# Latent attention: query features by one product with a table, and a pair's value products in one visit

### What does this kernel compute?

```python
def mla_mixer(q_a, kv_a, k_rope_raw, q_a_norm_g, w_uq, kv_a_norm_g, w_ukv, q_norm_g, k_norm_g, cos, sin):
    q = (rms_norm(q_a, q_a_norm_g) @ w_uq).reshape(b, l, MLA_HEADS, MLA_QK_DIM)
    kv = (rms_norm(kv_a, kv_a_norm_g) @ w_ukv).reshape(b, l, MLA_HEADS, MLA_NOPE + MLA_V_DIM)
    k_nope, v = jnp.split(kv, [MLA_NOPE], axis=-1)
    k_rope = jnp.broadcast_to(k_rope_raw[:, :, None, :], (b, l, MLA_HEADS, MLA_ROPE))
    k = jnp.concatenate([k_nope, k_rope], axis=-1)
    q = rms_norm(q, q_norm_g)
    k = rms_norm(k, k_norm_g)
    q = jnp.concatenate([q[..., :MLA_NOPE], apply_rope(q[..., MLA_NOPE:], cos, sin)], axis=-1)
    k = jnp.concatenate([k[..., :MLA_NOPE], apply_rope(k[..., MLA_NOPE:], cos, sin)], axis=-1)
    return blocked_causal_attention(q, k, v)   # softmax(q k^T / sqrt(96)) v
```

### What does the change do?

The query features of a head (gain, cosine and sine of the rotated part, and the sum of the two rotated terms) were four VectorE instructions and left 96 rows, packed so that the two heads' rows fit a zeroed 128-row tile. Now the table `trig` holds gain, cosine and sine for all 128 rows, one product writes all rows of `q_s`, and the rotated key part stands twice in `k_s`, so that the logits matmul adds the two terms. The turned probabilities lie in one tile, ordered so that all query blocks of one key block are neighbours. A pair's value products are one visit, at the first step of the next pair and ahead of its turn: for each key block and head one matmul over all later queries (widths 512, 384, 256, 128) in place of one for each pair of blocks. The last pair has two visits.

```diff
--- before.py
+++ after.py
@@ -478,9 +478,13 @@
 
         v_tok = at("v_tok", 104, [P, NT, XH * VD])
         o_raw = at("o_raw", 120, [P, KD, S])
-        probs_x = at("probs_x", 186, [P, 4, S])
-        turned_x = [[at(f"turned_x{s}{ti}", kb, [P, (ti + 1) * P]) for ti, kb in enumerate(kbs)]
-                    for s, kbs in enumerate(((49.5, 201, 198, 194), (55.5, 48.5, 199.5, 196)))]
+        probs_x = [at(f"probs_x{i}", kb, [P, w]) for i, (kb, w) in
+                   enumerate(((48.5, 3 * P), (190, 3 * P), (186, S), (188, S)))]
+        turned_x = at("turned_x", 192, [P, 20, P])
+
+        def turned_block(s, j, ti):
+
+            return 16 - 4 * j + ti if s else 3 * j + ti
         gm = at("gm", 170, [P, KD, S])
         q_s = at("q_s", 56, [P, 4, S])
         k_s = at("k_s", 64, [P, 4, S])
@@ -1353,21 +1357,22 @@
                 if n:
                     pe.wait_ge(x_turned_out, n)
                 for j in range(ti + 1):
-                    mm = pe.transpose(bank[6][:, j * P:(j + 1) * P], probs_x[:, n % 4, j * P:(j + 1) * P], ident[:, :])
+                    k = ti - j if h % 2 else j
+                    mm = pe.transpose(bank[6][:, k * P:(k + 1) * P], probs_x[n % 4][:, j * P:(j + 1) * P], ident[:, :])
                 mm.then_inc(x_turn, 1)
 
-            def pair_values(p, half):
-
-                pe.wait_ge(x_turned_out, 8 * p + 4 * half + 4)
-                if p and not half:
+            def pair_values(p, first, end):
+
+                pe.wait_ge(x_turned_out, 8 * p + 2 * end)
+                if p and not first:
                     pe.wait_ge(x_out, p)
-                for ti in (2 * half, 2 * half + 1):
-                    for j in range(ti + 1):
-                        for s in range(2):
-                            h = 2 * p + s
-                            mm = pe.matmul(bank[7][64 * s:64 * s + 64, ti * P:(ti + 1) * P],
-                                           v_tok[:, j, h * VD:(h + 1) * VD], turned_x[s][ti][:, j * P:(j + 1) * P],
-                                           start=(j == 0), stop=(j == ti))
+                for j in range(end):
+                    q = max(j, first)
+                    for s in range(2):
+                        h, b = 2 * p + s, turned_block(s, j, q)
+                        mm = pe.matmul(bank[7][64 * s:64 * s + 64, q * P:end * P], v_tok[:, j, h * VD:(h + 1) * VD],
+                                       turned_x[:, b:b + end - q, :].rearrange("p a b -> p (a b)"), start=(j == 0),
+                                       stop=(j == end - 1))
                 mm.then_inc(x_sum, 1)
 
             def of_kn(k):
@@ -1421,12 +1426,14 @@
                 if more and i == 2:
                     key_sums(p + 1)
                     query_sums(2 * p + 3)
+                if p and i == 0:
+                    pair_values(p - 1, 0, NT)
+                if not more and i == 6:
+                    pair_values(p, 0, NT - 1)
                 head_turn(n)
                 if last:
                     column_tile(st["mix_gate"][2 * p + 1], of_u2, part=(i, i + 1))
-                if n and n % 4 == 0:
-                    pair_values((n - 4) // 8, (n - 4) // 4 % 2)
-            pair_values(XH // 2 - 1, 1)
+            pair_values(XH // 2 - 1, NT - 1, NT)
 
 
             column_tiles(st["mla_out"], lambda k: (o_hi[k][:, :], o_lo[k][:, :]), n_lo["o"] - KD, pair=True)
@@ -2050,15 +2057,17 @@
                 h, ti = heads[n]
                 W = (ti + 1) * P
                 act.wait_ge(x_max, n + 1)
-                act.activation(probs_x[:, n % 4, 0:W], probs_x[:, n % 4, 0:W], ACT.Exp, bias=x_cols[:, 1, n:n + 1],
+                act.activation(probs_x[n % 4][:, 0:W], probs_x[n % 4][:, 0:W], ACT.Exp, bias=x_cols[:, 1, n:n + 1],
                                scale=-1.0, accum_out=x_cols[:, 2, n:n + 1]).then_inc(x_probs, 1)
 
             def head_turned(n):
                 h, ti = heads[n]
                 act.wait_ge(x_turn, n + 1)
                 if n >= 8:
-                    act.wait_ge(x_sum, n // 4 - 1)
-                act.copy(turned_x[h % 2][ti][:, :], bank[6][:, 0:(ti + 1) * P]).then_inc(x_turned_out, 1)
+                    act.wait_ge(x_sum, n // 8)
+                first, step = (turned_block(1, ti, ti), 4) if h % 2 else (ti, 3)
+                act.copy(turned_x[:, first:first + step * ti + 1:step, :],
+                         bank[6][:, 0:(ti + 1) * P].rearrange("p (a b) -> p a b", b=P)).then_inc(x_turned_out, 1)
 
             def values_out(half):
                 rows_out(st["v"][4 * half:4 * half + 4], lambda i: v_tok[:, i, half * S:(half + 1) * S])
@@ -2107,7 +2116,7 @@
             mix_gate(XH - 1)
             for i in range(4, KD - 1):
                 act.activation(o_hi[i][:, :], o_raw[:, i, :], ACT.Copy).then_inc(hi_ready, 1)
-            act.wait_ge(x_sum, XH)
+            act.wait_ge(x_sum, XH // 2 + 1)
             act.activation(o_hi[KD - 1][:, :], bank[7][:, :], ACT.Copy).then_inc(hi_ready, 1)
             after(st["mix_gate"][XH - 1])
             act.dma_start(r_back[:, :], r_dram).then_inc(h_back, 16)
@@ -2795,23 +2804,17 @@
             link(dve.scalar_tensor_tensor(rope[64:96, :], small2[64:96, :], k_gain[64:96, 1:2], trig[64:96, :],
                                           ALU.mult, ALU.mult))
             link(dve.tensor_tensor(rope[64:96, :], rope[64:96, :], rope_2[64:96, :], ALU.add))
+            link(dve.tensor_copy(rope[96:P, :], rope[64:96, :]))
+            link(dve.memset(trig[0:64, :], 1.0))
+            link(dve.tensor_scalar(trig[:, :], trig[:, :], gain("q_g", 0, P), None, ALU.mult))
             link(dve.memset(sq_q[QK:P, :], 0.0))
 
             dve.sem_inc(latent_consts, 1)
 
-            def query_features(h, part):
-
-                b, r0 = bank[1], 64 * (h % 2)
-                if part == 0:
-                    dve.wait_ge(head_sq, 3 * (h // 2) + (3 if h % 2 else 1))
-                    dve.tensor_scalar(q_s[r0:r0 + 64, h % 4, :], b[0:64, :], gain("q_g", 0, 64), None, ALU.mult)
-                    link(dve.scalar_tensor_tensor(rope[96:P, :], b[96:P, :], gain("q_g", 96, P), trig[96:P, :], ALU.mult,
-                                                  ALU.mult))
-                else:
-                    link(dve.scalar_tensor_tensor(b[64:96, :], b[64:96, :], gain("q_g", 64, 96), trig[64:96, :],
-                                                  ALU.mult, ALU.mult))
-                    r1 = 32 if h % 2 else 64
-                    free(dve.tensor_tensor(q_s[r1:r1 + 32, h % 4, :], b[64:96, :], rope[96:P, :], ALU.add))
+            def query_features(h):
+
+                dve.wait_ge(head_sq, 3 * (h // 2) + (3 if h % 2 else 1))
+                free(dve.tensor_tensor(q_s[:, h % 4, :], bank[1][:, :], trig[:, :], ALU.mult))
 
             def head_roots(p):
 
@@ -2845,11 +2848,11 @@
 
             def head_keys(h):
 
-                r0, r1 = (64, 32) if h % 2 else (0, 64)
+                r0 = 64 * (h % 2)
                 dve.wait_ge(rk_spread, h // 2 + 1)
                 dve.wait_ge(act_freed, st["head_k"][h // 2]["freed"][1])
-                dve.tensor_tensor(k_s[r0:r0 + 64, h % 4, :], k_raw[r0:r0 + 64, :], bank[2][r0:r0 + 64, :], ALU.mult)
-                dve.tensor_tensor(k_s[r1:r1 + 32, h % 4, :], rope[64:96, :], bank[2][r0:r0 + 32, :],
+                dve.tensor_tensor(k_s[0:64, h % 4, :], k_raw[r0:r0 + 64, :], bank[2][r0:r0 + 64, :], ALU.mult)
+                dve.tensor_tensor(k_s[64:P, h % 4, :], rope[64:P, :], bank[2][r0:r0 + 64, :],
                                   ALU.mult).then_inc(k_ready, 1)
 
             def head_max(n):
@@ -2859,7 +2862,7 @@
                 if n >= 4:
                     dve.wait_ge(x_turn, n - 3)
                 dve.wait_ge(x_logits, n + 1)
-                dve.tensor_tensor_reduce(out=probs_x[:, n % 4, 0:W], in0=bank[3 + n % 3][:, 0:W],
+                dve.tensor_tensor_reduce(out=probs_x[n % 4][:, 0:W], in0=bank[3 + n % 3][:, 0:W],
                                          in1=mask_x[:, S - W:S], scale=r_qk[:, h // 2 % 2, q:q + 1], scalar=3e38,
                                          op0=ALU.add, op1=ALU.min, accum_out=x_cols[:, 1, n:n + 1]).then_inc(x_max, 1)
 
@@ -2868,7 +2871,7 @@
                 W = (heads[n][1] + 1) * P
                 dve.wait_ge(x_probs, n + 1)
                 link(dve.reciprocal(x_cols[:, 3, n:n + 1], x_cols[:, 2, n:n + 1]))
-                dve.tensor_scalar(probs_x[:, n % 4, 0:W], probs_x[:, n % 4, 0:W], x_cols[:, 3, n:n + 1], 0.5,
+                dve.tensor_scalar(probs_x[n % 4][:, 0:W], probs_x[n % 4][:, 0:W], x_cols[:, 3, n:n + 1], 0.5,
                                   ALU.mult, ALU.mult).then_inc(x_scaled, 1)
 
             def values_out(half):
@@ -2888,18 +2891,11 @@
                 ins = dve.tensor_scalar(k_gain[r:r + 64, 0:1], gain("k_g", 0, 64), ROOT_SCALE, None, ALU.mult)
             link(ins)
             dve.sem_inc(latent_consts, 1)
-            for x in (q_s, k_s):
-                for h in range(4):
```

(19 more changed lines are left out.)

### What did one profiled run look like?

One profiled execution on the slowest core, in us unless ns is written; L12 is line 12 of the kernel. 1 busy time (PEld: TensorE's weight loads), 2 busy tenths in 40 slices (PEclk: granted clock), 3 DMA queues, 4 the chain that ended last, 5 costly groups with the idle time before them and its releaser, 6 DMA issues.

```text
span 1612.4 us, 22129 instructions
## 1 busy us (share of the span) xinstructions
PE 1590.4 (99%) x7779; PEld 1264.7 (78%) x7779; DVE 1046.4 (65%) x1684; ACT 742.1 (46%) x1287; POOL 661.0 (41%) x307
## 2 busy tenths in 40 slices
PE   7999999999999999999999999999999999999999
PEld 6688767777888888777778877777788888888887
DVE  6699586677436877777775078878586765566100
ACT  5423465565345555555553255454534443434220
POOL 4344563333454245244464332222254354444442
PEclk9999999999999999999999999999999999999999
DMA  6243322214333135211123322121333233333331
GB/s 213 79 118 95 89 79 66 66 53 143 92 105 105 53 113 166 78 54 53 53 62 95 91 69 63 53 66 53 112 97 100 79 105 93 102 91 103 93 98 59
DMA packets 40364, 143.39 MB, mean 89 GB/s; under 512 B 4494, under 2 KB 5166, under 8 KB 39894
## 3 DMA queue, kind: packets, MB, share of 16 engines
q1 hardware_dynamic: 37600, 131.96, 27.3%
q10 hardware_dynamic: 2678, 10.27, 1.9%
HBM read 137.63 MB, written 4.58 MB: 88 GB/s over the span
## 4 chain that ended last, share of the span: by engine, by line
PE 84%; issue 9%; DVE 3%; POOL 3%; ACT 1%; DMA 0%; POOLq 0%; DVEq 0%; ACTq 0%
PE bank L800 18%; PE bank L802 18%; PE bank L801 18%; PE bank L1463 4%; PE bank L1462 4%; PE bank L1461 4%; POOL w_lo L660 2%; PE bank L1347 2%; PE bank L851 1%; PE bank L852 1%; PE bank L853 1%; PE bank L1368 1%; PE bank L1356 1%; PE bank L1254 1%; PE bank L1260 1%
## 5 line engine op out<-in xcount | busy, mean ns | idle before, releaser
L660 POOL TENSOR_TENSOR w_lo<-w_raw,w_hi 128x1024 fp32r<-128x1024 f32 x241 | 592.7, 2463 | 915.7 <-ACT w_hi L1491 778.4
L800 PE MATMUL bank<-u_hi,w_hi 128*128 128x512 f32 x768 | 323.6, 421 | 0.8 <-ACT gm L2046 0.8
L1491 ACT ACTIVATE w_hi<-w_raw 128x1024 fp32r<-128x1024 f32 x197 | 207.3, 1056 | 210.5 <-PE bank L802 169.2
L802 PE MATMUL bank<-u_hi,w_lo 128*128 128x512 f32 x768 | 300.6, 391 | 0.0
L801 PE MATMUL bank<-u_lo,w_hi 128*128 128x512 f32 x768 | 299.7, 390 | 0.0
L800 PEld LDWEIGHTS bank<-u_hi,w_hi 128*128 128x128 f32 x768 | 144.5, 188 | 43.1 <-issue 13.5
L802 PEld LDWEIGHTS bank<-u_hi,w_lo 128*128 128x128 f32 x768 | 144.1, 188 | 31.4
L801 PEld LDWEIGHTS bank<-u_lo,w_hi 128*128 128x128 f32 x768 | 144.7, 188 | 30.4 <-issue 2.4
L1461 PE MATMUL bank<-u_hi,w_hi 128*128 128x512 f32 x288 | 112.0, 389 | 0.0
L1462 PE MATMUL bank<-u_lo,w_hi 128*128 128x512 f32 x288 | 112.0, 389 | 0.0
L1463 PE MATMUL bank<-u_hi,w_lo 128*128 128x512 f32 x288 | 112.0, 389 | 0.0
(11 more groups left out here) (486 smaller groups left out, 3416.0 us busy)
## 6 DMA issues: line engine op xcount, KB each, us to landing
w_raw<-weights SPq DMA_DIRECT2D x243, 512.0 KB, 3.6
xt<-x_t SPq DMA_DIRECT2D x8, 256.0 KB, 6.3
hank<-bias_dram ACTq DMA_DIRECT2D x8, 256.0 KB, 4.7
xt<-x_t ACTq DMA_DIRECT2D x1, 2048.0 KB, 8.9
h_dram<-h_res ACTq DMA_DIRECT2D x1, 2048.0 KB, 7.7
h_res<-h_dram ACTq DMA_DIRECT2D x1, 2048.0 KB, 7.4
out<-h_res SPq DMA_DIRECT2D x8, 256.0 KB
p_val<-p_t ACTq DMA_DIRECT2D x1, 512.0 KB, 11.1
```

Of the source, the lines that this page charges most:

```text
L660: pool.tensor_tensor(w_lo[:, j, :], w_raw[:, j, :], w_hi[:, j, :].bitcast(F32), ALU.subtract).then_inc(w_lo_ready, 1)
L800: pe.matmul(o, hi, xh, start=(i == 0), stop=False)
L802: mm = pe.matmul(o, lo, xh, start=False, stop=(i == n - 1))
L1491: act.activation(w_hi[:, c % RING, :], w_raw[:, c % RING, :], ACT.Copy).then_inc(w_hi_ready, 1)
```

### What were the times without the change?

| | |
|---|---|
| time, median of 3 (us) | 1613.94 (1613.84 to 1614.01) |
| the profiled execution: time, span (us) | 1614.17, 1612.4 |
| TensorE matmul busy | 1590.4 us, 99% |
| VectorE busy | 1046.4 us, 65% |
| ScalarE busy | 742.1 us, 46% |
| share of the chain that ended last: TensorE | 84% |
| attention stage (of the change) | about 945 to 1165 us |
| TensorE busy, 997 to 1024 us (about one pair) | 26.64 of 27.00 us |
| VectorE busy, 997 to 1024 us | 22.37 of 27.00 us |
| granted TensorE clock there | 1.00 |

### Faster or slower?

New time over old: 1.0018, so close to no change.

The changed kernel takes 1616.76 us (median of 21 runs, 1616.59 to 1618.33), the kernel before 1614.00 us beside it (median of 21, of which one stray run took 2684.54 us): ratio 1.0018, 95% interval 1.0012 to 1.0024, so 2.8 us slower. The profiled execution after took 1618.30 us, 1.5 us above the median, at a mean granted clock of 0.999; before it was 1614.17 us at 1.000. What follows is therefore read from distances inside the attention stage, where the granted clock is 1.00 in both.

The account below looks back on a forecast made before the run. TensorE was taken to set the end, about 28 us a pair of heads. Terms: -3.5 (spread wait) - 0.7 (one visit) + 3 (key wait) - 1 (smaller waits) = -2.2 us, giving 1611.8 us, range 1608.6 to 1613.9.

Parts of the forecast that it names:

- The outcome held likeliest: Whole kernel: time within 0.2% of the kernel before, chance 0.63; faster by more 0.31, slower 0.06.
- TensorE's wait for the inverse key roots: Before the spread: one product replacing four passes starts the roots earlier, removing 0.5 us seven times, 3.5 us.
- a wait of nearly 0.5 us for the second head's keys: Second head's logits, due at 1023.9 without the early visit, wait for keys finished at 1024.37; seven times, about 3 us.
- The rest of the 0.8 us would be kept: Between spread and next logits: of the early visit's 0.8 us, only nearly 0.5 us was counted as returning.
- One visit saves at best 0.23 us: Value products: one opening saved in each of eight pairs, at best 1.8 us; uncovered longer products may offset; counted 0.7 us.
- Some 1 us from smaller waits on VectorE: Smaller waits on VectorE that its shorter queue removes: some 1 us gained.
- The way to the slower side: Value products: a pair's 2.4 us becomes over 4 us, some 14 us in eight pairs, near 1626 us; slower 0.06.

### Why was the prediction wrong?

The main cause of the slowdown: the early value visit, 0.81 us a pair, stood where TensorE would otherwise have waited for other engines. The changed kernel moved it to the first step of the next pair, where TensorE has nothing to wait for: that stretch became 0.53 us longer, the old place only 0.13 us shorter. With the wide products put back into two visits at the old places, and nothing else changed, the kernel took 1612.64 us instead of 1616.76 us.

The visit stood in the shadow of a chain that starts when TensorE turns (transposes) the probabilities of step 4: ScalarE copies the turned block and makes the high part of a weight chunk (1.06 us), GpSimd makes the low part (2.38 us), VectorE's scaling of 512 probabilities ends only 0.28 us after GpSimd, and TensorE's turn of step 6 needs it. The trace of the kernel before holds the same chain (timeline; its first two rows belong to the gate bank, below):

```profile
1019.12 0.68 ACT L2046 ACTIVATE gm<-bank,half_b 128x512 f32<-128x512 f32 x1
...
1019.99 0.48 PE L800 MATMUL bank<-u_hi,w_hi 128*128 128x512 f32 x1
...
1021.46 0.49 PE L1356 MATMUL bank<-squares_f,probs_x 128*128 128x128 f32 x3
...
1022.36 1.06 ACT L1491 ACTIVATE w_hi<-w_raw 128x1024 fp32r<-128x1024 f32 x1
...
1023.50 2.40 POOL L660 TENSOR_TENSOR w_lo<-w_raw,w_hi 128x1024 fp32r<-128x1024 f32 x1 [1.81 <-ACT w_hi L1491]
...
1024.61 1.58 DVE L2871 TENSOR_SCALAR probs_x<-probs_x,x_cols 128x512 f32<-128x512 f32 x1
...
1026.35 0.60 PE L1356 MATMUL bank<-squares_f,probs_x 128*128 128x128 f32 x4
```

From the start of the turn of step 4 (1021.46) to the end of the scaling (1026.19) it took 4.73 us there and 4.70 us after (1023.29 to 1027.99), so the chain was as long with the visit as without it. From turn to turn the stretch took 4.89 us before, with the visit in it, and 4.76 us after, without it. With the old features put back beside the one wide visit, the wait for the keys was longer (0.53 us noted in place of 0.25 us) and the stretch still took 4.75 us: the chain over GpSimd sets it, not the keys. With that weight split two steps later the distance fell to 4.42 us and the kernel to 1614.17 us; what then stays is a wait for the keys, which VectorE makes behind the spread.

The forecast was 1611.8 us, 2.2 us faster than before; the changed kernel came out 2.8 us slower. The outcome held likeliest, a change of less than 0.2%, fits the measured ratio of 1.0018, but that is luck: the sum behind it has the wrong sign. Point by point:

- *TensorE's wait for the inverse key roots, which it spreads over the partitions, would go, 0.5 us a pair (3.5 us in all).* It went: 1.38 us became 0.86 us between the logits and the spread. The step that failed is to count it in full. By the trace, TensorE's next product needs the gate bank, which ScalarE reads (into `gm`) only after its copy and weight split of step 3; it had been free just in time before (`gm` done at 1019.80, the product at 1019.99), and half a microsecond sooner it was not. No run took this wait away. The stretch up to the turn of step 4 took 3.77 us before and 3.68 us after. With the new features alone a pair gained 0.12 us (27.92 us against 28.04 us), a kernel 1.5 us (1612.59 us against 1614.10 us), 0.6 us of it ahead of the first pair.
- *Removing the early visit would bring a wait of nearly 0.5 us for the second head's keys (about 3 us in all).* The mechanism was right; the wait is there in every pair, 0.25 us by the trace's note of idle time and 0.4 us from start to start (turn at 1025.23, logits at 1025.96, against 0.33 us when nothing is missing).
- *The rest of the 0.8 us would be kept.* This is the other step that failed. I followed one chain, over VectorE's keys, and not the one behind it, over GpSimd and the scaled probabilities; it took nearly 0.4 us more (last product's start 1027.44, turn at 1028.05, against 0.23 us). Without the visit the way from the turn of step 4 to the next logits fell by 0.90 us, from 1.23 us to 0.33 us; the two waits took 0.78 us of that back, which leaves the 0.13 us by which the stretch became shorter.
- *One visit saves at best 0.23 us, perhaps nothing.* It took 2.30 us against 0.81 + 1.68 = 2.49 us, 0.19 us less. The count of 0.7 us for eight pairs was too small, but harmless.
- *Some 1 us from smaller waits on VectorE.* Within the pairs nothing of the kind is seen. With the new features alone 0.6 us are gained ahead of the first pair, 0.5 us of it from one wait of a query projection for VectorE's old passes (3.94 us became 3.41 us there). The term was right in kind and too large.
- *The way to the slower side: wide products of two heads stop overlapping.* They don't: 8 wide records take 0.80 us where 12 narrow ones took 0.81 us. The range's upper end, 1613.9 us, was too low for another reason: the waits for the gate bank and for the scaled probabilities were left out.

The Trainium skill, in "SBUF — State Buffer", section "Who interferes with whom", says that VectorE in a two-port mode, which `tensor_scalar` can enter when its operands allow it, contends with GpSimd: the one that issues first holds the shared ports for its whole instruction, and the other is blocked. The trace agrees: this scaling, a `tensor_scalar`, takes 0.49 us alone and 1.85 us where GpSimd's pass had started before it, ending 0.28 us after the pass. The same section of the Trainium skill says that a VectorE instruction with at most one input in SBUF and outside those modes doesn't contend with GpSimd. The trace agrees: a key product, whose other input is in PSUM, takes 0.69 us almost wholly beside GpSimd's pass (from 1025.22), and the mean of all of them is 0.69 us.

### What carries over to other kernels?

Before moving work of the busiest engine, ask what that engine would wait for if the work weren't there: an instruction between a producer's start and its consumer can be free, and a later place can cost most of its time (here 0.53 us of 0.81 us, though one visit is cheaper than two). Follow every chain that ends in that stretch, not only the first, and through the engines that are mostly idle: here GpSimd, busy 7.1 us of a pair's 28, sets the pace by holding VectorE. When a wait is taken away, look for the next one that was just hidden by it, as ScalarE's read of the gate bank was.

### What did the runs show of the hardware?

The number of value matmuls has no price here: 28 records of 128 columns and 16 of up to 256 took 1.68 us and 1.67 us for the same columns. The scaling on VectorE is held by GpSimd even when it is small: 128 elements took 0.29 us alone and 1.94 us beside its pass. The idle note of TensorE's matmuls shows less than is lost: 0.24, 0.25 and 0.22 us stand at waits that cost nearly 0.4 us each from start to start, since a record lasts beyond the start of the next one when the engine is full (the turn at 1023.29 has 0.49 us, and the next logits start 0.33 us after it).
